# Index queries projected for tokens 64 to 255 alone in a two-layer hybrid decoder

## What was changed

The first 64 tokens have at most 64 causal keys, so the top-k takes them all whatever their score. In the index chunks the feature matmuls now stream tokens 64 to 255 alone: the high-weight matmul streams 2 x 192 columns through a three-dimensional access pattern where it streamed 512 in one run, and the low-weight one 192 where it streamed 256. ScalarE's copy and VectorE's addition behind them take 192 columns a bank too. The columns of `q_t` for the first 64 tokens are zeroed once at the start, and `penalty` sets the score rows of the first 64 tokens to zero (no key left out) after its own operation. The index logits are made over all tokens as before, and all other feature chunks are as they were.

```diff
--- before.py
+++ after.py
@@ -92,6 +92,10 @@
     Q_CHUNKS = UPS + N_OUT
     NC = MLP0 + QUARTERS * Q_CHUNKS
     LAST_OUT, LAST_DOWN = MLP0 - 1, NC - 1
+
+
+    ALL_KEYS = TOP_K
+    FROM = [ALL_KEYS if IDX0 <= c % NC < IDX0 + IDX_CHUNKS else 0 for c in range(DEPTH * NC)]
     DOWN_LAST0 = NC - N_OUT
     ALL = DEPTH * NC
 
@@ -499,19 +503,20 @@
             def feature_unit(c, u):
 
                 hi, lo = unit_hi(c, u), unit_lo(c, u)
+                n_tok = SEQ - FROM[c]
                 pe.wait_ge(lo_ready, c * UNITS + u + 1)
                 for n, b in enumerate(BANKS[c]):
                     if u == 0:
 
                         wait_bank(c, b)
                     cols = slice(n * P, (n + 1) * P)
+                    both = pw[:, b, 0:2 * n_tok].rearrange("p (a t) -> p a t", a=2)
                     for i in range(PAIR):
                         k = PAIR * u + i
-                        nc.tensor.matmul(pw[:, b, :], hi[:, i, cols], act_a[:, k].rearrange("p a t -> p (a t)"),
-                                         start=(k == 0), stop=False)
+                        nc.tensor.matmul(both, hi[:, i, cols], act_a[:, k, :, FROM[c]:SEQ], start=(k == 0), stop=False)
                     for i in range(PAIR):
                         k = PAIR * u + i
-                        last = nc.tensor.matmul(pw[:, b, SEQ:2 * SEQ], lo[:, i, cols], act_a[:, k, 0, :],
+                        last = nc.tensor.matmul(pw[:, b, n_tok:2 * n_tok], lo[:, i, cols], act_a[:, k, 0, FROM[c]:SEQ],
                                                 start=False, stop=(k == KT - 1))
                     if u == UNITS - 1:
                         last.then_inc(bank_full[b], 1)
@@ -847,7 +852,8 @@
 
                 for n, b in enumerate(BANKS[c]):
                     act.wait_ge(bank_full[b], USES[c][b] + 1)
-                    nc.scalar.activation(half[:, n, :], pw[:, b, SEQ:2 * SEQ], ACT.Copy).then_inc(half_copied, 1)
+                    n_tok = SEQ - FROM[c]
+                    nc.scalar.activation(half[:, n, FROM[c]:SEQ], pw[:, b, n_tok:2 * n_tok], ACT.Copy).then_inc(half_copied, 1)
 
             def hidden_hi(c):
 
@@ -1111,7 +1117,8 @@
                 for n, b in enumerate(BANKS[c]):
 
                     dve.wait_ge(half_copied, HC * FEATS[c] + n + 1)
-                    V.tensor_tensor(dst[:, n, :], pw[:, b, 0:SEQ], half[:, n, :], ALU.add).then_inc(bank_free[b], 1)
+                    V.tensor_tensor(dst[:, n, FROM[c]:SEQ], pw[:, b, 0:SEQ - FROM[c]], half[:, n, FROM[c]:SEQ], ALU.add) \
+                        .then_inc(bank_free[b], 1)
 
             def take_values(c, t):
                 b = BANKS[c][t]
@@ -1320,6 +1327,8 @@
             def penalty():
 
                 did(V.tensor_scalar(score[:], score[:], TAKEN / 2, NEG_INF, ALU.is_gt, ALU.mult))
+                steps.wait()
+                did(V.memset(score[0:ALL_KEYS, 0:P], 0.0))
                 steps.wait()
 
 
@@ -1579,6 +1588,7 @@
 
             V.memset(ones[:], 1.0).then_inc(ones_set, 1)
             did(V.memset(eps[:], LN_EPS))
+            did(V.memset(q_t[:, :, 0:ALL_KEYS], 0.0))
             for layer in range(DEPTH):
                 did(V.memset(one_less[:, layer:layer + 1], 1.0 - LAM_INIT[layer]))
                 did(V.memset(neg_init[:, layer:layer + 1], -LAM_INIT[layer]))
```

## The program it belongs to

```python
SEQ, DEPTH, IDX_HEADS, IDX_DIM, D_MODEL = 256, 2, 16, 128, 2048

def dsa_attention(q, k, v, q_idx, k_idx, w_idx, bias_table, top_k):
    ...
    def block(args):
        qb, qib, wb, start = args
        q_pos = start + jnp.arange(Q_BLOCK)
        causal = q_pos[:, None] >= k_pos[None, :]
        idx_logits = jnp.einsum('bqhd,bkd->bqhk', qib, k_idx).astype(jnp.float32)
        score = jnp.einsum('bqhk,bqh->bqk', jax.nn.relu(idx_logits), wb.astype(jnp.float32))
        score = jnp.where(causal[None], score, -jnp.inf)
        _, sel = lax.top_k(score, top_k)
        k_sel = gather(k, sel)
        v_sel = gather(v, sel).astype(jnp.float32)
        dist = q_pos[None, :, None] - sel
        bias = jnp.transpose(table[rel_bucket(dist)], (0, 3, 1, 2))
        s = jnp.einsum('bqhd,bqkhd->bhqk', qb, k_sel).astype(jnp.float32) * scale + bias
        s = jnp.where((dist >= 0)[:, None], s, NEG_INF)
        p = jax.nn.softmax(s, axis=-1)
        return jnp.einsum('bhqk,bqkhd->bqhd', p, v_sel).astype(v.dtype)
    ...

def hybrid_mixer(x, w_in, w_out, ...):
    h = x @ w_in
    aq, ak, av, bq, bk, bv, cq, ck, cv, iq, ik, iw = jnp.split(h, SPLIT_POINTS, axis=-1)
    a_out = ...                                  # differential attention, rms_norm
    b_out = ...                                  # stick-breaking attention, rms_norm
    top_k = min(TOPK_CAP, s // 4)                # 64
    k_idx = layer_norm(ik, ikn_g, ikn_b)
    c_out = dsa_attention(..., iq.reshape(b, s, IDX_HEADS, IDX_DIM), k_idx, w_idx, rel_bias[:, A_HEADS:], top_k)
    c_out = rms_norm(c_out.reshape(b, s, C_HEADS * HEAD_DIM), c_g)
    return jnp.concatenate([a_out, b_out, c_out], axis=-1) @ w_out

def reference(x, ...):
    for l in range(DEPTH):
        m = hybrid_mixer(x, w_in[l], w_out[l], ...)
        x = layer_norm(ALPHA * x + m, ln1_g[l], ln1_b[l])
        hdn = jnp.square(jax.nn.relu(x @ w_up[l]))
        x = layer_norm(ALPHA * x + hdn @ w_down[l], ln2_g[l], ln2_b[l])
    return x
```

## The kernel as it stood

| | before |
|---|---|
| median of 3 runs | 2438.08 us (2435.03 to 2438.36) |
| span of the profiled execution | 2435.9 us |
| TensorE matmul busy | 2419.1 us (99%), 12555 matmuls |
| TensorE weight load busy | 2064.2 us (85%) |
| VectorE busy | 1499.2 us (62%) |
| ScalarE busy | 1124.1 us (46%) |
| matmuls of L510 (feature, high weights, 512 wide) | 3456, mean 398 ns |
| matmuls of L514 (feature, low weights, 256 wide) | 3456, mean 278 ns |
| chain that ended last | TensorE 96%, of it L510 33% and L514 16% |

### Its profile

How to read it: one execution, slowest core, us unless ns; L and a number is a source line. 1 busy time by engine, 2 the same in 40 slices (tenths; PEclk the granted TensorE clock), 3 DMA queues, 4 the chain that set the end, 5 groups by cost and what they waited for, 6 DMA issues and landing times.

```text
span 2435.9 us, 30062 instructions
## 1 busy us (share of the span) xinstructions
PE 2419.1 (99%) x12555; PEld 2064.2 (85%) x12555; DVE 1499.2 (62%) x2070; ACT 1124.1 (46%) x1561; POOL 25.7 (1%) x60
## 2 busy tenths in 40 slices
PE   9999999999999999999999999999999999999998
PEld 8888888888888888888888888888888888888886
DVE  5576666577556556566675766666765654665566
ACT  4445544455345344344454444544553443443443
POOL 2000000000000000000000000000000000000001
PEclk9999999999999999999999999999999999999999
DMA  8555555656665555555555555556465565556553
GB/s 294 186 160 180 166 170 165 237 168 207 220 195 189 192 190 190 191 183 197 195 170 173 173 170 165 168 169 244 145 234 191 177 204 190 190 190 191 190 191 120
DMA packets 230040, 457.98 MB, mean 188 GB/s; under 512 B 7488, under 2 KB 12912, under 8 KB 228752
## 3 DMA queue, kind: packets, MB, share of 16 engines
q1 hardware_dynamic: 228288, 444.91, 55.9%
q0 software_dynamic: 1616, 11.14, 1.2%
HBM read 452.35 MB, written 3.67 MB: 187 GB/s over the span
## 4 chain that ended last, share of the span: by engine, by line
PE 96%; DVE 2%; DMA 1%; ACT 1%; issue 0%; SPq 0%; DVEq 0%; ACTq 0%
PE pw L510 33%; PE pw L514 16%; PE pw L526 14%; PE pw L528 14%; PE pw L527 14%; PE pa L615 1%; PE pa L691 1%; DMA gains<-in_idx_k_norm_b_dram 1%; PE pa L612 1%; DVE w_lo L1103 0%; DMA raw<-in_w_in_dram 0%; DVE act_a L1190 0%; PE pa L582 0%; PE pa L699 0%; ACT w_hi L843 0%
## 5 line engine op out<-in xcount | busy, mean ns | idle before, releaser
L1103 DVE TENSOR_TENSOR w_lo<-raw,w_hi 128x1024 fp32r<-128x1024 f32 (+1 forms) x804 | 972.6, 1225 | 653.5 <-ACT w_hi L843 645.9
L843 ACT ACTIVATE w_hi<-raw 128x1024 fp32r<-128x1024 f32 (+2 forms) x820 | 847.3, 1045 | 983.6 <-PE pw L528 513.6
L510 PE MATMUL pw<-act_a,w_hi 128*128 128x512 f32 x3456 | 1092.7, 398 | 0.5 <-DVE ikw L1265 0.4
L514 PEld LDWEIGHTS pw<-act_a,w_lo 128*128 128x128 f32 x3456 | 650.6, 188 | 152.6
L514 PE MATMUL pw<-act_a,w_lo 128*128 128x256 f32 x3456 | 680.5, 278 | 0.0
L510 PEld LDWEIGHTS pw<-act_a,w_hi 128*128 128x128 f32 x3456 | 528.7, 189 | 3.1 <-DVE ikw L1265 0.6
L526 PE MATMUL pw<-w_hi,act_b 128*128 128x512 f32 x1216 | 474.8, 390 | 0.1
L528 PE MATMUL pw<-w_hi,act_b 128*128 128x512 f32 x1216 | 473.8, 390 | 0.0
L527 PE MATMUL pw<-w_lo,act_b 128*128 128x512 f32 x1216 | 473.8, 390 | 0.0
L528 PEld LDWEIGHTS pw<-w_hi,act_b 128*128 128x128 f32 x1216 | 228.3, 188 | 47.6
L526 PEld LDWEIGHTS pw<-w_hi,act_b 128*128 128x128 f32 x1216 | 228.3, 188 | 47.3 <-DVE act_b L1397 0.9
(11 more groups left out here) (176 smaller groups left out, 1148.9 us busy)
## 6 DMA issues: line engine op xcount, KB each, us to landing
raw<-in_w_up_dram SPq DMA_DIRECT2D x128, 1024.0 KB, 5.3
raw<-in_w_down_dram SPq DMA_DIRECT2D x128, 1024.0 KB, 5.2
raw<-in_w_in_dram SPq DMA_DIRECT2D x124, 1024.0 KB, 5.1
raw<-in_w_out_dram SPq DMA_DIRECT2D x32, 1024.0 KB, 5.2
work<-in_ln_g_dram POOLq DMA_DIRECT2D x4, 1024.0 KB, 6.2
work<-in_ln_b_dram POOLq DMA_DIRECT2D x4, 1024.0 KB, 8.5
raw<-in_w_in_dram SPq DMA_DIRECT2D x7, 512.0 KB, 9.7
raw<-in_w_in_dram SPq DMA_DIRECT2D x8, 288.0 KB, 2.9
```

What stands on the lines that cost most here:

```text
L510: nc.tensor.matmul(pw[:, b, :], hi[:, i, cols], act_a[:, k].rearrange("p a t -> p (a t)"), start=(k == 0), stop=False)
L514: last = nc.tensor.matmul(pw[:, b, SEQ:2 * SEQ], lo[:, i, cols], act_a[:, k, 0, :], start=False, stop=(k == KT - 1))
L843: nc.scalar.activation(unit_hi(c, u)[:, i:PAIR, :], raw[:, PAIR * u + i:PAIR * (u + 1), 0:WIDTH[c]], ACT.Copy) \
L1103: V.tensor_tensor(unit_lo(c, u)[:, i:PAIR, :], raw[:, PAIR * u + i:PAIR * (u + 1), 0:WIDTH[c]], unit_hi(c, u)[:, i:PAIR, :].bitcast(F32), ...
```

## On the chip

Run time went down by 1.1%.

| | before | after |
|---|---|---|
| median | 2438.22 us (2435.03 to 2438.38, 4 runs) | 2408.22 us (2407.18 to 2409.66, 4 runs) |
| span of the profiled execution | 2435.9 us | 2407.1 us |
| TensorE matmul busy | 2419.1 us | 2387.4 us |
| TensorE weight load busy | 2064.2 us | 2054.4 us |
| VectorE busy | 1499.2 us | 1496.4 us |

The kernel is faster by 1.2%: the ratio is 0.9885, with a 95% interval of 0.9874 to 0.9896, or 25 to 31 us of 2438. The medians lie 30.0 us apart, the two profiled executions 28.8 us. (L510, L514 and L606 of before are now L516, L519 and L611.)

What follows compares the result with a forecast made beforehand. The prediction took TensorE to bound the kernel in the index chunks. 256 groups at 0.128 us save 33 us, less 2.6 us taken back by the first layer's wait, net about 30: 2438 - 30 = 2408 us, range 2399 to 2416.

Steps and rivals of the forecast that it cites:

- TensorE sets the pace there: Index chunks: TensorE is busy almost without a gap and VectorE and ScalarE wait for it, so the price per matmul counts.
- A 384-wide matmul costs 0.174 us: High-weight index matmuls: 384 columns should take 0.174 us, saving 0.053 us on each of two per group.
- the line between 512 and 256: fp32r matmul price by width: 0.227 us at 512 columns, 0.121 us at 256, so 0.41 ns a column between.
- A 192-wide one costs about 0.11 us: Low-weight index matmuls: held at about 0.11 us, not 0.094 us by width, saving 0.011 us on each of two per group.
- a floor under narrow matmuls: Narrow matmuls: about 0.11 us at least, the weight load no longer hidden; without it groups save 41 us, time 2401 us.
- The first layer gives back about 2.6 us: Layer 0's wait for normed index keys, held by a transfer of gains, takes back the 2.6 us saved by 20 groups.
- The slow matmuls behind the wait may last slightly longer: Layer 0, behind the wait for the index keys: slow matmuls may last slightly longer; no size given.
- The memsets are off the path: The two added memsets: short and off TensorE's path, no time put on them.
- The slower kernel: Low-weight index matmuls at plain fp32 rate, 0.39 us each: 138 us more, 27 back, about 2549 us; slower had chance 0.03.
- The sum: Whole kernel: 256 groups at 0.128 us save 33 us, less 2.6 us at layer 0's wait, net about 30 us.

## Afterwards

### Why the prediction was right

**The main cause.** The kernel is 28 to 30 us faster since TensorE, the bound of the index chunks, streams fewer columns there, and nearly all of it comes from the high-weight matmuls. Narrowing them alone from 512 to 384 columns gave 2413.0 us beside 2436.4 us before; narrowing the low-weight ones alone from 256 to 192 gave 2433.0 us. Per group of four matmuls these are 0.107 and 0.016 us, together 0.123; with both narrowed the trace shows 0.123 to 0.130 us, over 256 groups. The low-weight matmuls give so little since the load of the next 128 weight columns, about 0.11 us, sets the pace under them.

**TensorE sets the pace there.** Right. Its matmuls fill the index stretches before and after, and the time saved per group appears in the span: 13.5 us over 108 groups and 15.7 us over 128, or 0.125 and 0.122 us each.

**A 384-wide matmul costs 0.174 us, by the line between 512 and 256.** Right: with the high-weight matmuls narrowed alone, a pair of them took 0.35 us from its start to that of the matmul behind it, 0.175 us each. That the columns now come in two parts 256 apart costs nothing measurable.

**A 192-wide one costs about 0.11 us, not the 0.094 us of its columns.** Right, and this was the step that a count of columns would have missed. In the kernel before, pairs of 288 and 144 columns were 0.035 us dearer than the line allowed, and a floor under narrow matmuls explained it. With the low-weight matmuls at 192 alone a group took 0.681 us, which leaves (0.681 - 0.454) / 2 = 0.113 us for each. Streaming 128 columns in place of 192 left the kernel at 2408.8 us. Loading 64 weight columns in place of 128 on top of that gave 2397.3 us. There the distance from the start of one weight load to the next fell from 0.11 to 0.06 us behind a load of 64 columns and stayed at 0.11 us behind a load of 128. So what the floor is made of is the load of the next 128 weight columns, no longer covered by the matmul that it runs under. In the changed kernel the loads behind the two narrow matmuls are as far apart:

```profile
78.07 0.19 PEld L519 LDWEIGHTS pw<-act_a,w_lo 128*128 128x128 f32 x1
78.18 0.19 PEld L516 LDWEIGHTS pw<-act_a,w_hi 128*128 128x128 f32 x1
78.29 0.19 PEld L516 LDWEIGHTS pw<-act_a,w_hi 128*128 128x128 f32 x1
```

The Trainium skill, TensorE: Matmul & The Clock Gate, section "LDWEIGHTS (loading the stationary operand)", gives a weight load as its columns / 1.2 in ns, whatever the rows, which makes an estimate of 107 ns for 128 columns. The 0.11 us between loads and the 0.113 us per matmul agree with that within 6%; that the rows don't matter is shown by no run here.

The 0.113 us are a share of a group's time and not a distance between two starts. In the changed kernel the low-weight pair takes 0.20 us from start to start and the high-weight pair 0.37 us, where the high-weight pair took 0.35 us behind 256-wide low-weight matmuls: so part of the delay shows at the wide matmuls, whose own weights come late. Compare groups as a whole.

**The first layer gives back about 2.6 us.** Right in its main part, and somewhat more was lost. The 20 groups ahead of the wait for the index keys saved nothing: the stretch from the first index matmul to the end of the wait went from 17.48 to 18.21 us, so their 2.5 us and 0.7 more were given back. Of this the wait itself took 1.6 us, growing from 2.88 to 4.48. TensorE also ran out of split weights once, for 1.00 us (ScalarE had waited 4.67 us for the transfer of a weight piece, 3.65 before), and some 0.6 us went in smaller gaps. The step had taken the end of the wait as fixed, and it came 0.46 us later. That a faster TensorE did this isn't shown: the end lay at 58.06 us with the high-weight matmuls narrowed alone and at 59.06 us with the low-weight ones alone, against 59.05 us before, so it moves by more than that from one trace to another, and not with TensorE's speed. What moves it stays open.

**The slow matmuls behind the wait may last slightly longer.** They didn't. In the 3.93 us behind it the granted clock was 0.57 of full speed in both traces, close to the lower of its levels, 1.2 of 2.4 GHz, whether TensorE had idled 2.88 or 4.48 us ahead of it. The low clock followed an idle stretch in both, and the longer one made it no longer:

```profile
59.05:62.98 3.93, 3.93 (x15) 3.40 (x15) 3.90 (x5) 1.43 (x3) 0.00 (x0) 0.57 0.94 351
...
59.50:63.43 3.93, 3.92 (x16) 3.93 (x17) 3.90 (x5) 1.43 (x3) 0.00 (x0) 0.57 1.05 390
```

(Busy time in a stretch: PE, PEld, DVE, ACT, POOL, then granted clock, DMA share, GB/s; before, then after.)

**The memsets are off the path.** Right: 0.27 us at the start and 0.17 us in `penalty`, on VectorE, with no wait of TensorE behind them.

**The slower kernel.** It would have needed 192-wide fp32r matmuls at the rate of plain fp32 ones, put at 0.39 us. They cost 0.113 us, so nothing of it happened. (That rate was read from a row that counts 8 in 1.05 us; the kernel issues four matmuls there, so the trace has two records for each.)

**The sum.** It forecast 33 us for the groups less 2.6, or 30.2 us for the 236 groups behind the wait, at 0.128 us each. The stages show 29.2 us there, 0.124 us each, and 0.7 us lost ahead of it. That the median of 2408.2 us meets the forecast of 2408 to a fraction of a microsecond is luck: the two profiled executions lie 28.8 us apart and the interval of the difference is 25 to 31 us.

### What to carry to other kernels

Price a narrower matmul by the distance from the start of one whole group to the next, and look in the same trace for a matmul already narrower than the new one. Once a matmul streams less time than the next weights take to load (here about 0.11 us for 128 fp32r columns), cutting its columns further returns nothing, as here: 192 and 128 columns cost the same, and only the wide partner still pays. A saving ahead of a wait that a transfer ends can be lost whole, as the 2.5 us of the first layer's 20 groups were, so take it out of the sum before adding up.

### What the runs showed of the hardware that was not expected

- The same four matmuls (384, 384, 192, 192) ran at one of two steady rates, 0.567 or 0.573 us per group, at a granted clock of 1.00 both times. A rate held for a whole stretch and changed only where the index logits came between, at the same chunks of both layers. Before, with 256-wide low-weight matmuls, there was one rate, 0.696 to 0.697 us. The cause stays open.
- The busy share of weight loads doesn't tell whether they bind. It went from 14.73 of 16.86 us to 17.00 of 17.00 us in an index stretch, which fits the floor, but it was 10.62 of 10.62 us as well where only the high-weight matmuls were narrowed and the low-weight ones, at 256 columns and 0.12 us, were still above the floor. The records of loads are 0.188 us long and overlap; only the starts give the price.
- With 64 weight columns loaded, 0.514 - 2 x 0.174 = 0.166 us of a group are left for its two low-weight matmuls, less than the 0.180 us that were expected (0.113 and 0.067). The weight loads of such a group start 0.06, 0.11, 0.17 and 0.17 us apart: one low-weight matmul of 128 columns costs 0.06 us and the other the 0.11 us of a full load.
